# Matrix-state mixer: inverse key lengths, decay sums and shifts computed in the projection phase, the rest of the preparation on three engines

## The diff under test

The scaled keys, their squares and sums, the maximum, the logarithm and the inverse root move into the projection phase, and so do the decay scaling, the decay scan and the subtraction of each chunk's middle column. There the head sums stand on TensorE between the projections of a and g, and the projections of g wait for the banks that the sums used. In the preparation phase the first exponential gets a buffer of its own (`rise`), the key factor goes into the still unused `ar[:, :, 0]`, the two multiplications of `k` go to GpSimd, and the last exponential is written in place in `cum`. The core of the diff:

```diff
@@ projection phase, vector
+                dve.wait_ge(s["room"], 8 + 16)
+                for t in range(KT):
+                    dve.tensor_scalar(kk_[:, t, :], k[:, t, :], ch.p("kk", t, 1), None, ALU.mult).then_inc(s["kk_made"], 1)
+                step(dve.tensor_scalar(omka[:, :], ch.p("ka"), -1.0, 1.0, ALU.mult, ALU.add))
+                dve.wait_ge(s["done"], 26)
+                for t in range(KT):
+                    dve.wait_ge(s["room"], 8 + 28 + t + 1)
+                    step(dve.tensor_scalar(w[:, t, :], w[:, t, :], -float(np.exp(-0.5)), None, ALU.mult))
+                    dve.tensor_tensor_scan(cum[:, t, :], ch.c("seg"), w[:, t, :], 0.0, ALU.mult, ALU.add).then_inc(s["scanned"], 1)
+                for t in range(KT):
+                    dve.wait_ge(s["summed"], t + 1)
+                    dve.tensor_scalar(x2[:, t, :], ch.bank[(4 + 16 + t) % 8][:, 0:N], 1e-24, None, ALU.max).then_inc(s["ssum"], 1)
+                dve.wait_ge(s["scanned"], KT)
...
+                step(dve.tensor_copy(mcol[:, :, :].unsqueeze(3), pc[:, :, :, CH // 2 - 1:CH // 2]))
+                step(dve.tensor_tensor(pc, pc, mcol[:, :, :].unsqueeze(3).broadcast_to((P, KT, NCH, CH)), ALU.subtract))
@@ projection phase, tensor
+                    if n == 2:
+                        for t in range(KT):
+                            pe.wait_ge(s["squared"], t // 4 + 1)
+                            pe.wait_ge(s["room"], 8 + 28 + 8 + t + 1)
+                            pe.matmul(ch.bank[(4 + 16 + t) % 8][:, 0:N], ch.c("headsum"), x2[:, t, :], start=True, stop=True).then_inc(s["summed"], 1)
                     for t in range(KT):
                         tt = 28 + 8 * n + t
-                        pe.wait_ge(s["room"], max(tt + 1, 36))
+                        if n < 2:
+                            pe.wait_ge(s["room"], max(tt + 1, 36))
+                        else:
+                            pe.wait_ge(s["ssum"], t + 1)
@@ projection phase, scalar
+                act.wait_ge(s["done"], 28)
+                for f in range(2):
+                    act.wait_ge(s["kk_made"], 4 * f + 4)
+                    act.activation(x2[:, 4 * f:4 * f + 4, :], kk_[:, 4 * f:4 * f + 4, :], ACT.Square).then_inc(s["squared"], 1)
                 for n, dst in enumerate((w, a, g)):
+                    if n == 2:
+                        act.wait_ge(s["ssum"], KT)
+                        act.activation(x2[:, :, :], x2[:, :, :], ACT.Ln).then_inc(s["logged"], 1)
+                        act.wait_ge(s["logged"], 1)
+                        act.activation(x2[:, :, :], x2[:, :, :], ACT.Exp, scale=-0.5).then_inc(s["rooted"], 1)
@@ preparation phase, its new programs (the old ones are in the kernel above)
+                act.activation(rise[:, :, :], cum[:, :, :], ACT.Exp).then_inc(s["exps"], 1)
+                act.activation(em[:, :, :], mcol[:, :, :], ACT.Exp).then_inc(s["exps"], 1)
+                act.wait_ge(s["kk_scaled"], 1)
+                act.activation(x2[:, :, :], cum[:, :, :], ACT.Exp, scale=-1.0).then_inc(s["exps"], 1)
+                act.wait_ge(s["cum_less"], 1)
+                act.activation(cum[:, :, :], cum[:, :, :], ACT.Exp).then_inc(s["exps"], 1)
...
+                gp.wait_ge(s["mixed_k"], 1)
+                gp.tensor_tensor(k[:, :, :], k[:, :, :], ar[:, :, 0, :], ALU.mult).then_inc(s["fallen"], 1)
+                gp.wait_ge(s["fallen"], 1)
+                gp.wait_ge(s["exps"], 3)
+                gp.tensor_tensor(k[:, :, :], k[:, :, :], x2[:, :, :], ALU.mult).then_inc(s["fallen"], 1)
...
                 step(dve.tensor_tensor(kk_[:, :, :], kk_[:, :, :], x2[:, :, :], ALU.mult), s["kk_scaled"])
+                    ins = dve.tensor_scalar(ar[:, t, 0, :], a[:, t, :], ch.p("ka", t, 1), omka[:, t:t + 1], ALU.mult, ALU.add)
+                step(ins, s["mixed_k"])
+                dve.wait_ge(s["exps"], 3)
+                step(dve.tensor_tensor(cum[:, :, :], cum[:, :, :], w[:, :, :], ALU.subtract), s["cum_less"])
                 step(dve.tensor_tensor(a[:, :, :], a[:, :, :], kk_[:, :, :], ALU.mult))
+                step(dve.tensor_tensor(ar[:, :, 1, :], r[:, :, :], rise[:, :, :], ALU.mult))
...
                 step(dve.tensor_tensor(a[:, :, :], a[:, :, :], x2[:, :, :], ALU.mult))
+                dve.wait_ge(s["exps"], 4)
+                dve.wait_ge(s["fallen"], 1)
+                step(dve.scalar_tensor_tensor(ar[:, :, 0, :], kk_[:, :, :], -1.0, cum[:, :, :], ALU.mult, ALU.mult))
```

More of the change, by code:

```diff
@@ L1255, in rwkv_mixer @@
         edge = sb("edge", [P, KT, 1 + DB])
+        mcol, em, ec = sb("mcol", [P, KT, NCH]), sb("em", [P, KT, NCH]), sb("ec", [P, KT, len(SEGS)])
+        omka = sb("omka", [P, KT])
+        kk_, cum = xx, x1
         u = ch.u
@@ L1264, in rwkv_mixer @@
         with scratch(nc, "xh", [P, 2, KT, N], F32R) as xh, scratch(nc, "xl", [P, 2, KT, N], F32R) as xl, \
-                scratch(nc, "parts", [P, 2, 2, QW], F32R) as parts, Phase(nc, "dve edged mixed x_high x_low high_made split done room stored") as s:
+                scratch(nc, "parts", [P, 2, 2, QW], F32R) as parts, Phase(nc, "dve edged mixed x_high x_low high_made split done room stored kk_made squared summed ssum scanned logged rooted") as s:
             @s["block"].sync
@@ L1321, in _ @@
                 dve.wait_ge(s["mixed"], 6 * KT)
+                dve.wait_ge(s["room"], 8 + 16)
[11 more added lines that the diff above has]
+                dve.wait_ge(s["scanned"], KT)
+                pc = cum[:, :, 0:SEQ].rearrange("p k (c t) -> p k c t", c=NCH)
+                step(dve.tensor_copy(mcol[:, :, :].unsqueeze(3), pc[:, :, :, CH // 2 - 1:CH // 2]))
+                step(dve.tensor_tensor(pc, pc, mcol[:, :, :].unsqueeze(3).broadcast_to((P, KT, NCH, CH)), ALU.subtract))
+                dve.wait_ge(s["ssum"], KT)
             @s["block"].tensor
@@ L1390, in _ @@
                 act.wait_ge(s["room"], 8 + 52)
+                act.wait_ge(s["rooted"], 1)
         ar = sb("ar", [P, KT, 2, N])
[L1394 to L1397, removed]
+        with scratch(nc, "rise", [P, KT, N]) as rise, Phase(nc, "dve exps kk_scaled mixed_k fallen cum_less") as s:
@@ new lines, in _ @@
+                act.activation(em[:, :, :], mcol[:, :, :], ACT.Exp).then_inc(s["exps"], 1)
[3 more added lines that the diff above has]
+                act.activation(cum[:, :, :], cum[:, :, :], ACT.Exp).then_inc(s["exps"], 1)
+                act.wait_ge(s["exps"], 4)
+            @s["block"].gpsimd
+            def _(gp):
+                gp.wait_ge(s["mixed_k"], 1)
[3 more added lines that the diff above has]
+                gp.tensor_tensor(k[:, :, :], k[:, :, :], x2[:, :, :], ALU.mult).then_inc(s["fallen"], 1)
+                gp.wait_ge(s["fallen"], 2)
@@ L1423, in _ @@
                 step = Steps(dve, s["dve"])
+                step(dve.tensor_tensor(kk_[:, :, :], kk_[:, :, :], x2[:, :, :], ALU.mult), s["kk_scaled"])
                 for t in range(KT):
[L1425 to L1441, removed]
@@ L1442, in _ @@
-                step(dve.tensor_tensor(k[:, :, :], k[:, :, :], x2[:, :, :], ALU.mult))
-                step(dve.tensor_tensor(a[:, :, :], a[:, :, :], kk_[:, :, :], ALU.mult))
[L1445 to L1448, removed]
@@ L1449, in _ @@
-                dve.wait_ge(s["exp2"], 2)
-                step(dve.tensor_tensor(ar[:, :, 1, :], r[:, :, :], x2[:, :, :], ALU.mult))
-                xc = x2[:, :, 0:SEQ].rearrange("p k (c t) -> p k c t", c=NCH)
+                    ins = dve.tensor_scalar(ar[:, t, 0, :], a[:, t, :], ch.p("ka", t, 1), omka[:, t:t + 1], ALU.mult, ALU.add)
+                step(ins, s["mixed_k"])
+                dve.wait_ge(s["exps"], 3)
+                step(dve.tensor_tensor(cum[:, :, :], cum[:, :, :], w[:, :, :], ALU.subtract), s["cum_less"])
@@ L1452, in _ @@
+                step(dve.tensor_tensor(a[:, :, :], a[:, :, :], kk_[:, :, :], ALU.mult))
+                step(dve.tensor_tensor(ar[:, :, 1, :], r[:, :, :], rise[:, :, :], ALU.mult))
+                xc = rise[:, :, 0:SEQ].rearrange("p k (c t) -> p k c t", c=NCH)
                 step(dve.tensor_copy(ec[:, :, 0:NCH].unsqueeze(3), xc[:, :, :, CH - 1:CH]))
-                step(dve.tensor_copy(ec[:, :, NCH:].unsqueeze(3), bt(x2)[:, :, :, DT - 1:DT]))
-                dve.sem_inc(s["used"], 1)
-                dve.wait_ge(s["exp3"], 1)
@@ L1456, in _ @@
-                step(dve.tensor_tensor(k[:, :, :], k[:, :, :], x2[:, :, :], ALU.mult))
+                step(dve.tensor_copy(ec[:, :, NCH:].unsqueeze(3), bt(rise)[:, :, :, DT - 1:DT]))
                 step(dve.tensor_tensor(a[:, :, :], a[:, :, :], x2[:, :, :], ALU.mult))
[L1459 to L1462, removed]
+                dve.wait_ge(s["exps"], 4)
```

## The computation

```python
r = xr @ w_r; k = xk @ w_k; v = xv @ w_v
w_log = -softplus(-(w0 + tanh(xw @ w1) @ w2)) - 0.5
a = sigmoid(a0 + (xa @ a1) @ a2)
g = sigmoid(xg @ g1) @ g2
kk = hd(k * k_k)
kk = kk / maximum(sqrt(sum(kk * kk, -1, keepdims=True)), 1e-12)   # per head of 64
k = k * (1 + (a - 1) * k_a)
decay = exp(-exp(hd(w_log)))
S, y = rwkv7_scan(S0, hd(r), decay, hd(k), hd(v), -kk, kk * hd(a))
```

## The kernel as it stood

| what | value |
|---|---|
| time, median of 3 (range) | 2759.64 us (2757.7 to 2763.08) |
| the profiled execution's own time | 2768.13 us |
| its span | 2766.3 us |
| TensorE busy over the span | 2318.2 us (84%) |
| VectorE, ScalarE, GpSimd busy | 1440.1, 1068.9, 56.6 us |
| mean granted TensorE clock | 0.898 |
| stretch 872.7 to 930 us: TensorE, VectorE, ScalarE, GpSimd busy | 5.88, 40.95, 15.41, 0.00 us |

### One profiled run, no edit

How to read it: one execution, slowest core, us unless ns; L and a number is a source line. 1 busy time by engine, 2 the same in 40 slices (tenths; PEclk the granted TensorE clock), 3 DMA queues, 4 the chain that set the end, 5 groups by cost and what they waited for, 6 DMA issues and landing times. The chain is left out here.

```text
span 2766.3 us, 44498 instructions
## 1 busy us (share of the span) xinstructions
PE 2318.2 (84%) x17640; PEld 2102.9 (76%) x17640; DVE 1440.1 (52%) x2408; ACT 1068.9 (39%) x1944; POOL 56.6 (2%) x44
## 2 busy tenths in 40 slices
PE   6898678999696387869997954699979996779998
PEld 6786555999694387669997944499978784539998
DVE  3353645654563734376545464765453435637645
ACT  3321434543343222155434422555343314426533
POOL 0000000000000000100000041100000000000000
PEclk9999798999898687689999977799999997789999
DMA  6631645455241000134543400345435425165552
GB/s 235 213 103 45 213 167 182 160 167 163 83 147 68 5 2 2 66 111 163 165 160 115 160 31 31 135 160 168 161 114 209 154 87 198 66 225 171 166 163 86
DMA packets 109405, 361.01 MB, mean 131 GB/s; under 512 B 12820, under 2 KB 13716, under 8 KB 105748
## 3 DMA queue, kind: packets, MB, share of 16 engines
q1 hardware_dynamic: 106900, 354.02, 38.5%
q10 hardware_dynamic: 2304, 4.20, 0.4%
HBM read 346.20 MB, written 28.61 MB: 135 GB/s over the span
## 5 line engine op out<-in xcount | busy, mean ns | idle before, releaser
L306 PE MATMUL bank<-uh,parts 128*128 128x288 f32 x1856 | 554.3, 299 | 30.1 <-DVE ul L360 30.1
L598 DVE TENSOR_TENSOR parts<-ring,parts 128x1024 fp32r<-128x1024 f32 x328 | 401.0, 1224 | 338.1 <-ACT parts L528 338.1
L307 PE MATMUL bank<-ul,parts 128*128 128x288 f32 x1856 | 550.3, 297 | 0.0
L308 PE MATMUL bank<-uh,parts 128*128 128x288 f32 x1856 | 548.5, 296 | 0.0
L528 ACT ACTIVATE parts<-ring 128x1024 fp32r<-128x1024 f32 x328 | 345.8, 1058 | 494.3 <-issue 241.8
L306 PE MATMUL bank<-hidden_high,parts 128*128 128x288 f32 x1280 | 383.1, 299 | 35.7 <-DVE hidden_low L652 35.7
L307 PE MATMUL bank<-hidden_low,parts 128*128 128x288 f32 x1280 | 381.2, 298 | 0.0
L308 PE MATMUL bank<-hidden_high,parts 128*128 128x288 f32 x1280 | 379.6, 297 | 0.0
L306 PEld LDWEIGHTS bank<-uh,parts 128*128 128x128 f32 x1856 | 350.8, 189 | 31.9 <-DVE ul L360 31.5
L308 PEld LDWEIGHTS bank<-uh,parts 128*128 128x128 f32 x1856 | 352.2, 190 | 0.0
L307 PEld LDWEIGHTS bank<-ul,parts 128*128 128x128 f32 x1856 | 351.2, 189 | 0.4
(11 more groups left out here) (519 smaller groups left out, 3430.4 us busy)
## 6 DMA issues: line engine op xcount, KB each, us to landing
ring<-in_wts SPq DMA_DIRECT2D x428, 512.0 KB, 3.5
xp<-in_cmp SPq DMA_DIRECT2D x112, 256.0 KB, 3.0
raw<-in_slc SPq DMA_DIRECT2D x64, 256.0 KB, 3.9
shared<-in_slc SPq DMA_DIRECT2D x64, 256.0 KB, 3.9
out_win_out<-in_win SPq DMA_DIRECT2D x16, 1016.0 KB
raw<-in_winT SPq DMA_DIRECT2D x8, 1024.0 KB, 7.7
shared<-in_winT SPq DMA_DIRECT2D x8, 1024.0 KB, 7.0
w<-in_w SPq DMA_DIRECT2D x2, 2048.0 KB, 8.1
```

Source lines behind the costliest of these rows:

```text
L306: pe.matmul(out, wh, src_h(k), start=(start and k == 0), stop=False)
L307: pe.matmul(out, wh, src_l(k), start=False, stop=False)
L308: mm = pe.matmul(out, wl, src_h(k), start=False, stop=(stop and k == 7))
L598: dve.tensor_tensor(parts[:, n % NHIGH, 1, :], ring(ch, first + n), parts[:, n % NHIGH, 0, :].bitcast(F32), ALU.subtract).then_inc(s["spli ...
```

## Expected

Bound by a dependent vector and scalar chain between projections and first chunk. Preparation loses 35.6 us, projections lengthen by 5 us, leaving 30 us saved (1.1%): 2730 us, between 2723 and 2739 us.

## Measured

The kernel now needs 0.74% less time.

| | before | after |
|---|---|---|
| time, median (range) | 2758.67 us (2756.42 to 2763.08, 4 runs) | 2738.56 us (2737.25 to 2740.81, 4 runs) |
| ratio | 1 | 0.9926, 95% interval 0.9909 to 0.9943 |
| span of the profiled execution | 2766.3 us | 2739.0 us |
| first to last eviction of the small projections | 840.29 to 872.11: 31.82 us | 841.23 to 876.93: 35.70 us |
| preparation, first vector step to end of the last | 874.40 to 929.61: 55.21 us | 879.27 to 907.55: 28.28 us |

The kernel became 20.1 us faster (the ratio's interval is 15.7 to 25.1 us). In the traces the stretch that the change touches lost 23.0 us: the preparation lost 26.9 and the projection phase gained 3.9.

What follows compares the result with a forecast made beforehand.

Steps and rivals of the forecast that it cites:

- GpSimd's two products of 2304 columns: In the preparation: they take about 10.7 us beside vector work and end near 17 us, before the vector engine.
- the forecast's 30.6 us: Whole changed stretch: the preparation loses 35.6 us, the projection phase lengthens by 5 us; given as 30 us saved.
- The chain of the vector engine: Preparation: dependent vector and scalar steps cost 55.2 us, hidden by no other work; 19.6 us remain after the change.
- The longer projection phase: Projections: two squares delay evictions about 2 us, g projections start some 4 us later; lengthening put at 5 us.
- The way to a slower kernel: TensorE's clock in slices 15 to 17 falls to half: loss some 62 us, about 2792 us; slower given 0.02.
- the two likelier misses: GpSimd slowing beside the vector engine, and a longer wait for g: a few microseconds each.

## Afterwards

### Why the prediction was right in direction and range, and 8.6 us off in its likeliest case

The main cause of the measured 20.1 us is that work moved from the preparation into the projection phase. In the preparation, steps of VectorE and ScalarE waited for each other in one chain with TensorE almost idle; in the projection phase most of the moved work fits beside other work, and that phase grew by only 3.9 us. The forecast of 2730 us had this right: the preparation fell from 55.21 to 28.28 us, and the next phase's first transposes came 23.0 us earlier in the traces, measured from the first eviction of the small projections. Most of it is the move into the projection phase: with that move alone, and the old serial preparation kept for the rest, the preparation took 31.65 us, which is 23.6 of the 26.9 us that it lost, and the kernel 2740.07 us, against 2761.11 before in the same comparison. That is a ratio of 0.9920, against 0.9926 for the whole change, so what the new order of the preparation added, 3.37 us in the traces, cannot be told apart in the kernel's time.

**The step that failed** is "GpSimd's two products of 2304 columns take about 10.7 us beside vector work". Their size was near enough (4.91 and 4.90 us), but "beside" was wrong. In these traces a two-input product on VectorE and one on GpSimd took turns; each waited until the other's whole instruction was done. In the changed kernel two vector products took 7.29 and 7.27 us in place of 2.56, and with the two k products left out the phase fell from 28.28 to 18.83 us, just under the 19.6 us that the forecast had for it. That is 9.45 us of the gain gone, more than the whole distance to the forecast. With the two products put on VectorE the phase took 24.02 us and the kernel 2732.48 us, so the split with GpSimd was worse than none by 4.26 us of the phase. That the time still fell within the forecast's 2723 to 2739 us is in part luck: it lies 0.4 us inside the upper end, and the loss to GpSimd was above what the forecast allowed for it. In the traces the sum closes: the forecast's 30.6 us (35.6 less 5), less 9.45 for GpSimd, plus 0.8 for a preparation that without GpSimd takes 18.83 us and not 19.6, plus 1.1 for a projection phase that grew by 3.9 us and not 5, gives the 23.0 us found.

The shared-port rule in the Trainium skill, page "SBUF — State Buffer", sections "Who interferes with whom" and "SBUF: two separate sides", says this: a vector instruction with two inputs in SBUF contends with a GpSimd instruction that reads SBUF, and the pair of ports is locked for the whole instruction, not divided. The traces agree: with GpSimd's products cut into eight pieces each, the first two vector products beside them took 3.03 us, 0.47 us over their 2.56, and each had one piece to wait for, not the rest of the product.

**The chain of the vector engine** (no other work hides the preparation, and what it loses leaves the total): right. The lost 23.0 us in the traces lie inside the measured interval of 15.7 to 25.1 us. The phase and the time also fall together over the variants: 31.65 us with the move alone and 2740.07 us in all, 28.28 and 2738.56 with the whole change, 24.02 and 2732.48 with the k products on VectorE, 18.83 and 2727.09 without them.

**The longer projection phase**, put at 5 us: it was 3.9 us (31.82 to 35.70 us between the first and last eviction). Of its two delays one counted. ScalarE's two squares took 2.20 us ahead of the evictions, as forecast at about 2, but by the last eviction of a that delay was gone: it ended 21.03 us after the first eviction of the small projections, and 21.04 us before the change. The g projections waited for the head sums and started 4.0 us later from that first eviction, as forecast, and kept their 1.36 us each; that is the whole 3.9 us. Their evictions caught up, six in 1.90 us, after the inverse roots. The first matmuls of g on TensorE, before and after:

```profile
860.72 0.75 PE L1354 MATMUL bank<-hl,ring 128*128 128x288 f32 x2
```

```profile
865.63 0.65 PE L1382 MATMUL bank<-hl,ring 128*128 128x288 f32 x2
```

**The way to a slower kernel**, a lower TensorE clock in the stages after: it did not come. In the two chunk phases that follow, the granted clock was 0.79 before and 0.82 after, and 0.50 and 0.59 in the decode part behind them. Of the two likelier misses that the forecast named, the longer wait for g did not come, and GpSimd and VectorE beside each other did, larger than the "few microseconds" and with both of them waiting.

### What to carry to other kernels

Before elementwise work is split between VectorE and GpSimd, ask whether the two instructions that will run at the same time both read SBUF and whether the vector one has two inputs there: in this kernel such a pair cost the sum of both, and the slower engine's 4.9 us replaced a 2.56 us step. One input is no safe case either, as the copies below show. Look at the durations of the rows that stay: here the rows that grew, on the same operands, held their wait inside the instruction, where no idle time in brackets shows it. The move into the earlier phase took 23.6 us out of the preparation and put 3.9 us into the projection phase, and most of the gain of this mixed change came from that half.

### What the runs showed of the hardware beyond that

- The small copies wait as well. With GpSimd in pieces, two vector copies of 16 and 64 columns took 0.65 and 0.75 us, in place of 0.17 and 0.22 without GpSimd beside them, though they have one input. They ended 0.03 and 0.06 us after the piece that was open (894.58 after 894.55, and 895.36 after 895.30).
- A GpSimd product of 288 columns with no vector instruction beside it took 0.784 us, and one of 2304 columns 4.9 us by the ends of the rows, so eight pieces cost an estimated 1.4 us more than one instruction of the same work.
- A wait of an engine for its own last instruction has a price: eight key factors of 288 columns took 3.69 us with a wait after each and 2.81 us with one at the end, into another tile. The eight key scalings, with the same operands, took 3.20 us with the waits and 2.33 us without.
- A phase that the change does not touch moved too. The decode part of this mixer, with the same work, took about 37 us in the profiled execution before and 33 us after, with the granted clock at 0.50, its lower level of 1.2 GHz, throughout, and at 0.59. From its first transposes to the first matmul of the next phase it took 42.1 us before, 38.0 with the change, and 36.6 to 36.7 in the traces of the four other kernels.

The windows view of the decode part (us, busy time and count of PE, PEld, DVE, ACT, POOL, then PEclk, DMA share, GB/s; both windows close just before the last matmuls, the first one ten of them earlier), before:

```profile
1122.80:1160.00 37.20, 34.77 (x384) 28.55 (x392) 10.00 (x18) 2.13 (x5) 8.05 (x8) 0.50 0.03 9
```

And after:

```profile
1100.30:1133.50 33.20, 30.72 (x394) 24.80 (x394) 10.05 (x18) 2.13 (x5) 8.06 (x8) 0.59 0.03 10
```

The 4.1 us here and the 23.0 us of the changed stretch are nearly all of the 27.3 us between the two spans, while the medians differ by 20.1. With one trace of the kernel before, no run shows whether the shorter decode part belongs to the change or to that one execution. A change of a few microseconds is therefore read from its own stage, and not from two spans.
